# A two-layer block's Fourier mixer in radix 4, its modulation moved behind the token transform, and the first expert tile routed between output products

## The diff under test

The token transform of the 512 latent tokens is split by output residue modulo 4, and that of the 256 context tokens by residue modulo 2; sums and differences of normalised token tiles are made first (f_z), and the tables shrink. Shift and scale, constant over tokens, are brought into columns by small products and are applied by ScalarE as it evicts the token transform. The first block now holds modulation(0), the Fourier layer and the first expert layer. Context tiles go first (ORDER). The first tile is normalised and two of its heads are routed between output products. Router weights are split by head in the arena and loaded over two queues; in the second layer they are all issued at once. The gathers of the first layer wait for the last output product.

```diff
+    def fourier_sp(sp):
+        sp.dma_start(c_in, cc).then_inc(sem("c_in"), 16)
+        xt = x.rearrange("(t p) d -> p t d", p=P)
+        for pair in range(NT // 2):
+            sp.dma_start(X[:, 2 * pair:2 * pair + 2, :], xt[:, 2 * pair:2 * pair + 2, :]).then_inc(sem(f"x_in{pair}"), 16)
+        sp.dma_start(f_ident, ident).then_inc(sem("e0_tables"), 16)
+        sp.dma_start(at(SMALL_AT + 340, TOPK), iota).then_inc(sem("e0_tables"), 16)
+        sp.dma_start(f_cols, cols0).then_inc(sem("f_cols_in"), 16)
+        wm = w_mod[0].rearrange("(k p) n -> p k n", p=P)
+        for ch in range(EARLY):
+            sp.dma_start(f_weights(ch), wm[:, :, ch * 512:(ch + 1) * 512]).then_inc(sem(f"m0_w{ch}"), 16)
+            if ch == 0:
+                sp.dma_start(at(F_DFT_L_AT, 1536), dft_l).then_inc(sem("dft_in"), 16)
+                sp.dma_start(at(F_DFT_C_AT, 512), dft_c).then_inc(sem("dft_in"), 16)
+                sp.dma_start(at(F_DFT_G_AT, 256), dft_g).then_inc(sem("dft_in"), 16)
+        late_load(sp, 0, 0, 2 * LATE)
+
+    def fourier_pool(pool):
+        four = four_w.rearrange("(k p) n -> p k n", p=P)
+        late_tables(pool, 0)
+
+        pool.wait_ge(sem("m0_product"), EARLY)
+        for half in range(2):
+            pool.dma_start(f_wout[:, half * KD // 2:(half + 1) * KD // 2, :],
+                           four[:, half * KD // 2:(half + 1) * KD // 2, :]).then_inc(sem(f"wout_in{half}"), 16)
...
+        act.wait_ge(sem("f_coef"), 1)
+        for g in range(GROUPS):
+            act.wait_ge(sem("f_token"), g + 1)
+            wait(act, "f_chan", g - 1)
+            ab = f_ab(g)
+            lat = PS[:, 0:2 * 512].rearrange("p (r c k) -> p c k r", r=4, c=2)
+            con = bank(2).rearrange("p (r c k) -> p c k r", r=2, c=2)
+            for c in range(2):
+                nc.scalar.activation(ab[:, c, 0:SEQ].rearrange("p (k r) -> p k r", r=4), lat[:, c, :, :], ACT.Copy,
+                                     scale=f_scale[:, g, 0:1])
+                nc.scalar.activation(ab[:, c, SEQ:].rearrange("p (k r) -> p k r", r=2), con[:, c, :, :], ACT.Copy,
+                                     scale=f_scale[:, g, 1:2])
+            act.drain()
+            nc.scalar.activation(ab[:, 0, 0:1], PS[:, 0:1], ACT.Identity, scale=f_scale[:, g, 0:1],
+                                 bias=f_shift[:, g, 0:1])
+            nc.scalar.activation(ab[:, 0, SEQ:SEQ + 1], bank(2, 1), ACT.Identity, scale=f_scale[:, g, 1:2],
+                                 bias=f_shift[:, g, 1:2]).then_inc(sem("f_parts"), 1)
+            if g >= 1:
+                chan_out(g - 1)
+        chan_out(GROUPS - 1)
...
+        for lo, hi in ((0, LT), (LT, NT)):
+            for t in range(lo, hi, 2):
+                dve.wait_ge(sem(f"x_in{t // 2}"), 16)
+            dve.wait_ge(sem("f_rms"), 1 if lo == 0 else 2)
+            nc.vector.reciprocal(rstd[:, lo:hi], rstd[:, lo:hi])
+            dve.drain()
+            half = (hi - lo) // 2
+            for t in range(lo, lo + half):
+                nc.vector.tensor_scalar(f_z[t], X[:, t, :], rstd[:, t:t + 1], None, ALU.mult)
+            dve.drain()
+            for t in range(lo + half, hi):
+                nc.vector.scalar_tensor_tensor(out=f_z[t], in0=X[:, t, :], scalar=rstd[:, t:t + 1], in1=f_z[t - half],
+                                               op0=ALU.mult, op1=ALU.subtract)
+            dve.drain()
+            for t in range(lo, lo + half):
+                last = nc.vector.scalar_tensor_tensor(out=f_z[t], in0=X[:, t + half, :],
+                                                      scalar=rstd[:, t + half:t + half + 1], in1=f_z[t],
+                                                      op0=ALU.mult, op1=ALU.add)
+            if lo == 0:
...
+                nc.vector.tensor_tensor(f_z[6], f_z[0], f_z[1], ALU.subtract)
+                dve.drain()
+                last = nc.vector.tensor_tensor(f_z[0], f_z[0], f_z[1], ALU.add)
+            last.then_inc(sem("f_norm"), 1)
...
+        dve.drain().then_inc(sem("f_coef"), 1)
+        dve.wait_ge(sem("m0_product"), EARLY)
+        for j in range(LATE - 2):
+            late_sum(dve, 0, 2 * j)
+            if j >= 1:
+                late_out(dve, 0, j - 1)
+            late_sum(dve, 0, 2 * j + 1)
+        late_out(dve, 0, LATE - 3)
+        dve.drain()
...
+    def fourier_finish(dve, i):
+
+        t = ORDER[i]
+        dve.wait_ge(sem("f_out"), i + 1)
+        nc.vector.tensor_tensor(f_res, f_out_ps(i), at(F_GA1_AT + t // LT * D, D), ALU.mult
+                                ).then_inc(sem("f_out_read"), 1)
+        dve.drain()
+        nc.vector.tensor_tensor(X[:, t, :], X[:, t, :], f_res, ALU.add).then_inc(sem("f_done"), 1)
+        dve.drain()
...
+    def fourier_pe(pe):
+        def product(ch):
+            pe.wait_ge(sem(f"m0_w{ch}"), 16)
+            wait(pe, "m0_row", ch - 1)
+            for k in range(KD):
+                last = nc.tensor.matmul(bank(6 + ch % 2)[0:2, :], silu_c[:, k, :], f_weights(ch)[:, k, :],
+                                        start=(k == 0), stop=(k == KD - 1))
+            last.then_inc(sem("m0_product"), 1)
+
+        def columns(ch):
+            pe.wait_ge(sem("m0_row"), ch + 1)
+            for b in range(4):
+                o = 2 * (4 * ch + b)
+                last = nc.tensor.matmul(f_cols_ps[:, o:o + 2], f_row(ch)[:, b * P:(b + 1) * P], f_ident[0:2, 0:2],
+                                        start=True, stop=True)
+            if ch == EARLY - 1:
+                last.then_inc(sem("m0_cols"), 1)
+
+        def token_transform(g):
+            wait(pe, "f_parts", g)
+            for o, z, tab, first, end in ((0, 0, 0, True, True), (2, 6, 1, True, True),
+                                          (1, 2, 2, True, False), (3, 2, 3, True, False),
+                                          (1, 3, 4, False, True), (3, 3, 5, False, True)):
+                nc.tensor.matmul(PS[:, o * 256:(o + 1) * 256], f_z[z][:, g * P:(g + 1) * P], f_dftL[:, tab, :],
+                                 start=first, stop=end)
+            if g == 0:
+                pe.wait_ge(sem("f_norm"), 2)
+            for r in range(2):
+                last = nc.tensor.matmul(bank(2)[:, r * 256:(r + 1) * 256], f_z[LT + r][:, g * P:(g + 1) * P],
+                                        f_dftC[:, r, :], start=True, stop=True)
+            last.then_inc(sem("f_token"), 1)
+
+        def channel_transform(g):
+
+            pe.wait_ge(sem("f_parts"), g + 1)
+            wait(pe, "f_chan_out", g)
+            for o, lo, hi in ((bank(3), 0, SEQ), (bank(6, 256), SEQ, SEQ + CTX)):
+                for tab in range(2):
+                    last = nc.tensor.matmul(o, f_dftG[:, tab, :], f_ab(g)[:, tab, lo:hi],
+                                            start=(tab == 0), stop=(tab == 1))
+            last.then_inc(sem("f_chan"), 1)
+
+        pe.wait_ge(sem("silu"), 1)
+        product(0)
+        product(1)
+        pe.wait_ge(sem("e0_tables"), 32)
+        columns(0)
+        product(2)
+        columns(1)
+        pe.wait_ge(sem("dft_in"), 48)
+        pe.wait_ge(sem("f_norm"), 1)
+        product(3)
+        columns(2)
+        columns(3)
+        token_transform(0)
+        for g in range(1, GROUPS):
+            token_transform(g)
+            channel_transform(g - 1)
+            if g in (3, 5, 7):
+                late_spread(pe, 0, (g - 3) // 2)
+        channel_transform(GROUPS - 1)
+
+    def fourier_out(pe, i):
+
+        t = ORDER[i]
+        if i == 0:
+            pe.wait_ge(sem("f_chan_out"), GROUPS)
+        wait(pe, "f_out_read", i - 1)
+        for part in range(2):
+            if i == 0:
+                pe.wait_ge(sem(f"wout_in{part}"), 16)
+            for half in range(2):
+                for k in range(part * KD // 2, (part + 1) * KD // 2):
+                    last = nc.tensor.matmul(f_out_ps(i)[:, half * 512:(half + 1) * 512], YT[:, k, t * P:(t + 1) * P],
+                                            f_wout[:, k, half * 512:(half + 1) * 512],
+                                            start=(k == 0), stop=(k == KD - 1), skip_group_check=True)
+        last.then_inc(sem("f_out"), 1)
...
-            W(pe, "wq", 16 * min(r + 1, PEER_HEADS))
+            pe.wait_ge(sem(f"wq{head}"), 16 * (layer + 1))
...
+        def load_wq(eng, h):
+            eng.dma_start(wq[:, h, :, :], peer_wq[layer].rearrange("(k p) n -> p k n", p=P)[:, :, h * 256:(h + 1) * 256]
+                          ).then_inc(sem(f"wq{h}"), 16)
...
+                    fourier_sp(sp)
+                    sp.wait_ge(sem("m0_late_spread"), LATE)
+                    for h in range(4, 7):
+                        load_wq(sp, h)
+                    sp.wait_ge(sem("f_done"), NT)
+                    load_wq(sp, 7)
...
+                    fourier_pool(pool)
+                    pool.dma_start(keys, keys_t[0]).then_inc(S("keys"), 16)
+                    pool.wait_ge(sem("f_token"), GROUPS)
+                    for h in range(4):
```

(273 more changed lines are left out.)

237 lines of the change are left out of this document (45 added, 192 removed).

## The program it belongs to

```python
hl = modulate(rmsnorm(xl, norm_g[i, 0]), sh1_l, sc1_l)     # h * (1 + scale) + shift
...
hg = h.reshape(B, L, FOURIER_GROUPS, D_MODEL // FOURIER_GROUPS)
f = jnp.fft.fft2(hg, axes=(1, 3), norm='ortho').real
y = f.reshape(B, L, D_MODEL) @ w_out
...
xl = xl + ga1_l * yl
hl = modulate(rmsnorm(xl, norm_g[i, 1]), sh2_l, sc2_l)
xl = xl + ga2_l * peer_ffn(hl, ...)    # top-16 of 128x128 keys a head, gather u and v rows
```

## The kernel as it stood

| what | value |
|---|---|
| median of the timed runs | 4190.07 us |
| the profiled execution's own time | 4189.17 us |
| its span | 4186.8 us |
| mean rate of memory traffic over the span | 347 GB/s |
| expert gathers (L1206) | x1280, 1361.66 MB with their queue |
| gathers waited for by VectorE (L1139) | 528.9 us |
| output products of the Fourier layer (L517), busy | 83.0 us |
| late sums of both layers (L359), busy | 121.2 us |
| rate, first two of 40 slices of the span | 237, 151 GB/s |
| rate, slices 4 to 7 (the first expert stage, from its start on) | 415, 413, 413, 415 GB/s |
| traffic of the windows 0 to 20 us and 20 to 40 us | 334, 382 GB/s |

### Profiler output for the unedited kernel

The page is one execution under the profiler, slowest core; times in us unless marked ns, Lnnn a source line. Parts: engine busy times, 40 slices in busy tenths (PEclk is TensorE's granted clock), DMA queues, the critical chain, the costliest instruction groups (busy, mean ns, idle before and its releaser), DMA issues. The chain is left out here.

```text
span 4186.8 us, 30906 instructions
## 1 busy us (share of the span) xinstructions
PE 3481.9 (83%) x8896; PEld 1631.0 (39%) x8896; DVE 3090.0 (74%) x7542; ACT 612.4 (15%) x1514; POOL 1464.2 (35%) x1305
## 2 busy tenths in 40 slices
PE   5978888888888888888887999986888888888886
PEld 2433343343443334343332444433344343434432
DVE  5837878888888878878786554726878888888876
ACT  1101111111111111111111102601111111111111
POOL 0004444444444444444441000003444444444442
PEclk8989999999999999999999998988999999999999
DMA  6449999999999999999997431009999999999998
GB/s 237 151 150 415 413 413 415 415 413 406 411 414 412 415 415 406 408 414 410 409 413 313 176 134 42 1 21 365 420 414 409 407 417 414 413 410 412 411 412 328
DMA packets 236443, 1451.98 MB, mean 347 GB/s; under 512 B 22632, under 2 KB 39660, under 8 KB 72044
## 3 DMA queue, kind: packets, MB, share of 16 engines
q0 software_dynamic: 189392, 1361.66, 79.5%
q1 hardware_dynamic: 46880, 88.34, 5.9%
HBM read 1447.82 MB, written 2.10 MB: 346 GB/s over the span
## 5 line engine op out<-in xcount | busy, mean ns | idle before, releaser
L1097 PE MATMUL ps<-arena 128*128 128x512 f32 x5120 | 2434.9, 626 | 571.4 <-DVE arena L1164 562.8
L1206 POOL DMA_INDIRECT arena<-experts,arena x1280 | 1449.3, 1132 | 2475.1 <-PE ps L1097 1740.5
L1139 DVE CUSTOM_DVE_ANT_0 arena<-arena 128x1024 f32<-128x1024 f32 x1280 | 1558.7, 1223 | 530.9 <-DMA arena<-experts,arena 528.9
L1097 PEld LDWEIGHTS ps<-arena 128*128 128x128 f32 x5120 | 981.5, 198 | 1877.4 <-issue 1064.6
L1120 ACT ACTIVATE arena<-arena 128x2 f32<-128x2 f32 x640 | 130.1, 203 | 2819.7 <-DVE arena L1139 2809.7
L1164 DVE TENSOR_SCALAR arena<-arena 128x128 f32<-128x128 f32 x1280 | 387.8, 358 | 33.4 <-ACT arena L1120 23.4
L938 PE MATMUL ps<-arena 128*128 128x256 f32 x1280 | 293.7, 383 | 3.7 <-DMA arena<-peer_wq 3.7
L938 PEld LDWEIGHTS ps<-arena 128*128 128x128 f32 x1280 | 245.9, 192 | 72.0 <-issue 37.5
L585 PE MATMUL ps<-arena 128*128 128x512 f32 x512 | 226.2, 598 | 2.3 <-DMA arena<-diff_w_in 2.3
L585 PEld LDWEIGHTS ps<-arena 128*128 128x128 f32 x512 | 97.0, 192 | 119.6 <-issue 119.6
L359 DVE SCALAR_TENSOR_TENSOR arena<-arena 128x512 f32<-128x512 f32 x168 | 121.2, 749 | 8.5 <-issue 0.4
(11 more groups left out here) (147 smaller groups left out, 1960.6 us busy)
## 6 DMA issues: line engine op xcount, KB each, us to landing
arena<-experts,arena POOLq DMA_INDIRECT x1280, 11.5
arena<-w_mod SPq DMA_DIRECT2D x8, 2048.0 KB, 14.2
arena<-w_mod SPq DMA_DIRECT2D x16, 1024.0 KB, 5.2
arena<-peer_wq SPq DMA_DIRECT2D x16, 1024.0 KB
arena<-w_mod POOLq DMA_DIRECT2D x16, 1024.0 KB, 5.5
arena<-diff_w_in SPq DMA_DIRECT2D x6, 2048.0 KB, 9.1
arena<-b_mod SPq DMA_DIRECT2D x8, 512.0 KB, 12.2
arena<-four_w SPq DMA_DIRECT2D x2, 2048.0 KB, 8.7
```

The lines of the kernel that those rows point to most:

```text
L1097: last = nc.tensor.matmul(acc(t)[:, half * 512:(half + 1) * 512], diag[:, n % SLOTS, :], ring[:, n % SLOTS, D + half * 512:D + (half + 1) ...
L1139: last = nc.vector.tensor_tensor_reduce(out=u_row, in0=u_row, in1=h_of(t), scale=1.0, scalar=0.0, op0=ALU.mult, op1=ALU.add, accum_out=dot ...
L1206: nc.gpsimd.indirect_dma_start(out=ring[:, n % SLOTS, :], out_offset=None, in_=experts, in_offset=bass.IndirectOffsetOnAxis(ap=idx_sb[:, u ...
```

## Timing with the edit

Change in run time: -1.4%.

The changed kernel takes 4129.57 us (median of 4 runs, 4127.73 to 4134.95) for 4191.64 us of the kernel before, timed beside it (4188.73 to 4198.77). The ratio is 0.9855, with a 95% interval of 0.9844 to 0.9867: about 61 us, or 1.5%, faster.

The account below looks back on a forecast made before the run. The way to the first gather was taken to bound the stage, transfers setting the pace after it. From 4190 us, 38 for the earlier first gather and 8 and 6 for router weights gave 4138 us, between 4118 and 4163.

Parts of the forecast that it names:

- a group at 6.8 us: Token transform: eight 256-wide products, 3.8 us, plus about 3.0 us waiting for ScalarE's eviction, for 11.3 us before.
- first outputs near 128 us: End of the Fourier transform: eight groups, three spreads and the last evictions were to end near 128 us.
- The early start: Token transform's start: little earlier than 67.3 us, with weights landed at about 48 us, then product and columns, 62 us.
- Interleaving the routing: Output stage: routing done among the output products, the last ending at about 250 us; gathering starts 38 us earlier than 288.
- the last term: Output stage on TensorE: 14 us counted for routing products and spreads standing among the output products.
- the third wait: Output stage: TensorE, waiting in order for the spreads behind late sums, was to wait 5 us after the third product.
- this term: Output stage with interleaved routing: gathering held until the last product at about 250 us, 38 us earlier than 288.
- the loading of the router's weights ahead of the gathers: Both expert layers: weights loaded ahead no longer compete with gathers, 8 us in the first layer, 6 in the second.
- The danger named: Gather stage running otherwise: a loss of 2% in its 3,230 us, 415 to 407 GB/s, gives 4203 us.
- the price of 65 us: Gather stage: cost of a 2% loss in its 3,230 us, the strongest way to a slower end.

## Afterwards

### Why the prediction was right, and which steps were off

The forecast was 4138 us (4118 to 4163), faster with 0.94; measured were 4129.6 us.

**The main cause: a shorter transform ahead of the first gather.** From the first gather on, transfers run at 406 to 414 GB/s in both kernels (windows of 100 us and more), so the end moves with that gather. It came at 245.4 us for 288.6, 43.2 us earlier. The group period of the Fourier stage fell from 11.28 to 6.47 us, and with it the first output product from 172.1 to 124.2 us. With TensorE's latent products issued three times, so that a group takes 11.65 us, and all else as changed, the first gather went back to 287.4 us, 42.0 us later, and the time to 4168.3 us, a ratio of 0.9958 to the kernel before for 0.9855: about 43 of the 61 us are the transform's time on TensorE (39 by the times alone, but the kernel before ran 6 us faster beside this run). The prediction had a group at 6.8 us, 3.8 of products and 3.0 until ScalarE's eviction lets the next group begin, and first outputs near 128 us. The step was right; the second part was 2.74 us (81.47 to 84.21 in a group) and the first 3.73. Over eight groups that is 2.6 us of the 4.9 by which the stretch from the transform's start to the first output product was shorter than forecast, 61.2 for 66 us.

**The early start.** The forecast was that the transform can hardly begin earlier than the 67.3 us of before, at 62 us, since all modulation weights must be in and multiplied first. It began at 63.05 us.

**Interleaving the routing: the mechanism right, the arithmetic wrong.** The prediction said that late sums, spreads and routing products stretch the output stage and hold the last output product until 250 us, and it put TensorE's waits at 7, 3 and 5 us; they were 7.22, 4.07 and 1.11 us. But its written sum does not reach its own result: after a first product ending at 142 us, five of 13.8 us, 15 us of waits and 14 us of routing products and spreads give 240 us, not "about 250". The trace has 138.0 to 244.5 us, 106.5 us: 73.4 us of products (two of them slowed to 14.95 and 16.60 us), 12.4 us of waits and 20.7 us of spreads, routing products and small gaps. Mis-sized are the last term, 14 for 20.7 us, and the third wait, 5 for 1.1 us; the slower products were left out; a first product 4 us earlier made up for part. As its own terms add up, the first gather would have come 48 us earlier and not 38; the measured 43.2 lies between, so that this term came as near as it did partly by luck. With routing put back behind the outputs, the first gather came at 259.7 us: hiding 27 us of routing brought 14.3 us, since the last output product ends 12.0 us later for it. Even then the outputs took 108.4 us for 86.1 before: five of the eight spreads stand among them in the new order, for two before, with the waits that they bring. The early first output, 47.9 us, and the hidden routing, 29.6 us (the first gather stood 30.5 us behind the last product before, 0.9 now), less 34.3 us by which the output stage grew, make the 43.2 us.

**The sums are not the whole stretch.** With three quarters of the late sums' terms left out, the first gather came only 8.3 us sooner, and the 4.07 us wait did not move: it is the chain of add, scale and read behind a spread.

**Router weights.** The prediction gave the loading of the router's weights ahead of the gathers 8 us in the first layer and 6 in the second. The gather stages became 5.9 and 10.6 us shorter. In the second layer the first gather came 2.2 us later behind the block's start: with eight loads issued at once, the first head's product waits 2.78 us for its weights (1.87 before) and takes 6.60 us (5.10 before). Ahead of the first gather there, the 16 DMA engines were busy 0.97 of the time at 324 GB/s, for 0.61 and 198 GB/s before: the gain comes from filling a path that the chained loads left idle. By these rates 9.4 MB moved in that stretch for 5.3, and the 4.1 MB more would take 9.9 us at 412 GB/s, an estimate beside the 10.6 measured. With the loads late and chained again, both stages went back to within 0.2 us of before (1957.0 and 1305.5 us). That confirms the mechanism; the terms were mis-sized, 8 for 5.9 us and 6 for 8.4 us net. The Trainium skill, page "DMA: Bandwidth & Descriptors", section "Issuing engines are not separate DMA queues", says that transfers of different issuing engines interleave on the same 16 DMA engines. The trace agrees: with both queues at work the rate from 2776 to 2780 us was 377 GB/s, for 371 before with one queue (2821 to 2825 us). What the second queue is worth by itself is not shown, as it was undone together with the issue at once.

**The other side.** The danger named was a gather stage that runs otherwise, 407 for 415 GB/s. It did not: in the window from 1000 to 2000 us both kernels moved 411 GB/s. The stages for which it was priced last 3262 us (1957.1 and 1305.3), not 3,230; the price of 65 us stays.

In the profiles the last gather came 53.4 us earlier: 43.2 at the first gather, 5.9 and 10.6 in the stages, less 2.2 ahead of the second stage and 4.1 between the layers, where the attention took 5.2 us longer at a granted clock of 0.89 for 0.92. The prediction had no term for the latter.

Moving the modulation behind the transform was not tried alone. The tripled transform bounds what it and the other edits ahead of the outputs, the earlier start included, bring beside the shorter products: there the first output product began 5.9 us before that of the kernel before (166.18 for 172.06), at nearly its group period.

### What to carry to other kernels

Where a kernel ends in a long stage bound by transfers, look for its first transfer: what is saved ahead of it is saved nearly in full (of 42.0 us at the first gather here, 39.1 were left at the end of its stage), and what must be loaded anyway belongs ahead of it too, in a stretch where the memory path idles. Before interleaving a latency chain with other work on an in-order engine, add up what the inserted work and the waits ahead of it do to the stage that hosts it: here 27 us hidden cost 12 us of it. A wait that does not change when the suspected work is cut to a quarter has another cause, and the order on the releasing engine shows it.

### What had not been expected of the hardware

Short waits of TensorE cost more than their own length. After 7.22 and 4.07 us of idle time the next output products took 14.95 and 16.60 us for 13.9 to 14.0, 3.6 us in all, and the spread right behind the first wait 3.78 us for 1.88; behind the wait of 1.11 us the product took its 14.00 us. The windows of the changed kernel show the granted clock at 0.74 and 0.83 there, 1.00 in the stretches from 100 to 140 and from 180 to 240 us; the two levels are 1.2 and 2.4 GHz:

```profile
140.00:160.00 20.00, 12.86 (x24) 5.64 (x25) 18.93 (x29) 0.00 (x0) 0.00 (x0) 0.74 0.46 157
160.00:180.00 20.00, 15.93 (x32) 6.67 (x31) 11.42 (x16) 1.44 (x3) 0.00 (x0) 0.83 0.16 52
```

Over the two products alone, 150.7 to 165.5 and 171.4 to 188.0 us, it was 0.93 and 0.84 on the mean, and 0.84 of 16.6 us is 13.9: the clock accounts for the slowing. Its size differs between executions: behind waits of 7.21 and 4.07 us in the kernel with the router weights late, the products took 14.44 and 15.70 us.

ScalarE's scaled eviction that gathers four residues from PSUM in steps took 0.69 us for 128x512, a plain copy of the same size 0.59 us: the reordering, feared as slow, cost 0.1 us together with the scale.
